# Moving the value projection of a hybrid encoder kernel out of its attention tiles into the Fourier stage

## The diff under test

The spectral stage now scales each tile by its norm while casting it (`dve_xb`), transposes it with TensorE and the identity (`pe_T`), and uses the transposed tile for two projections: v (`pe_V`, eight matmuls of 384 columns) and u (`pe_proj`, eight of 392). The row DFT is a matmul of its own on u (`pe_G`), with an eviction of u before it (`dve_u`) and one of its result behind it (`act_d`). v is evicted by ScalarE, stored to DRAM in pairs of tiles (`v_store`), and read back by a DMA for each main tile (`sp_vr`). The v projection and its eviction in the main tiles are gone; what stood around them keeps its order. v's weights are loaded as float32 at the start and scaled by VectorE. The first four hT are transposed by TensorE at the end of the spectral stage (`pe_Tp`), and so are abT and FT of tile 0; VectorE or ScalarE evicts them. Several buffers and weight loads are placed anew.

```diff
+    vd = nc.dram_tensor("vd", [16384, 384], BF16).ap()
...
         def pe_T(pe, u):
-            v = u // 2
-            pe.wait_ge(a_cb, v + 1)
-            pe.wait_ge(a_f1, u + 1)
-            W(pe, a_ht, 2 * u - 2)
-            for h in range(2):
-                for c in range(4):
-                    mm = pe.matmul(bk[2 * (u % 2) + h][:, c * 128:(c + 1) * 128], lhsT=XB[v % 2][:, u % 2, (4 * h + c) * 128:(4 * h + c + 1) * 128], rhs=F1S[u % 4], start=True, stop=True)
-                mm.then_inc(a_T, 1)
+            pe.wait_ge(a_cb, u + 1)
+            W(pe, a_ht, u - 1)
+            for k in range(8):
+                mm = pe.transpose(out=bkT[u % 2][:, k, :], in_=XB[u % 3][:, k * 128:(k + 1) * 128], identity=ident)
+            mm.then_inc(a_T, 1)
+
+        def pe_V(pe, u):
+            a = NPJ[u]
+            pe.wait_ge(a_ht, u + 1)
+            if a == 0:
+                pe.wait_ge(s_wv, 8)
+                pe.wait_ge(p_we, 16)
+            W(pe, a_ve, a)
+            for k in range(8):
+                mm = pe.matmul(bk[4][:, 0:384], lhsT=HS[u % 2][:, k, :], rhs=Wv[:, k, :], start=(k == 0), stop=(k == 7))
+            mm.then_inc(a_v, 1)
 
         def pe_proj(pe, u):
             a = NPJ[u]
-            pe.wait_ge(a_ht, 2 * u + 2)
-            W(pe, a_d, a - 1)
-            if a == 0:
-                pe.wait_ge(p_we, 16)
+            W(pe, a_u, a - 1)
             for k in range(8):
-                mm = pe.matmul(bk[4 + a % 2][:, 0:392], lhsT=HS[u % 2][:, k, :], rhs=Wp[:, k, :], start=(k == 0), stop=(k == 7))
+                mm = pe.matmul(bk[2 + a % 2][:, 0:392], lhsT=HS[u % 2][:, k, :], rhs=Wp[:, k, :], start=(k == 0), stop=(k == 7))
             mm.then_inc(a_pj, 1)
 
+        def pe_G(pe, u):
+            a = NPJ[u]
+            pe.wait_ge(a_u, a + 1)
+            W(pe, a_d, a)
+            pe.wait_ge(s_f1, 32)
+            pe.matmul(bk[5][:, 0:392], lhsT=F1['p' if u < 64 else 's'], rhs=US[a % 2], start=True, stop=True).then_inc(a_g, 1)
+
+        def pe_Tp(pe, f):
+            pe.wait_ge(m_xn, f + 1)
+            if f < 2:
+                pe.wait_ge(a_ht, NTILE - 1 + f)
+            else:
+                pe.wait_ge(m_hp[f % 2], 1)
+            for k in range(8):
+                mm = pe.transpose(out=bkT[f % 2][:, k, :], in_=XQ[f][:, k * 128:(k + 1) * 128], identity=ident)
+            mm.then_inc(m_tp, 1)
...
             for u in range(NTILE):
                 if u + 1 < NTILE:
                     pe_T(pe, u + 1)
+                else:
+                    pe_Tp(pe, 0)
+                if not IS_MEM[u]:
+                    pe_V(pe, u)
+                if u >= 1 and not IS_MEM[u - 1]:
+                    pe_G(pe, u - 1)
+                if u == NTILE - 1:
+                    pe_Tp(pe, 1)
                 if not IS_MEM[u]:
                     pe_proj(pe, u)
                 elif u % 2:
                     pe_kv(pe, (u - 64) // 2)
                 if u in TILE_OF:
                     pe_unit2(pe, TILE_OF[u])
+            pe_Tp(pe, 2)
+            pe_G(pe, NTILE - 1)
+            pe_Tp(pe, 3)
...
+        def act_v(act, u):
+            a = NPJ[u]
+            w = a // 2
+            act.wait_ge(a_v, a + 1)
+            W(act, s_vs[w % 4], 16 * (w // 4))
+            act.activation(out=VS[w % 4][:, a % 2, :], in_=bk[4][:, 0:384], func=AF.Copy).then_inc(a_ve, 1)
+
+        def v_store(act, w):
+            act.wait_ge(a_ve, 2 * w + 2)
+            c0 = 2 * (w % 32)
+            act.dma_start(out=vd_c['ps'[w // 32]][:, c0:c0 + 2, :], in_=VS[w % 4]).then_inc(s_vs[w % 4], 16)
 
         def act_d(act, u):
             a = NPJ[u]
             w = a // 2
-            act.wait_ge(a_pj, a + 1)
+            act.wait_ge(a_g, a + 1)
             W(act, s_gs[w % 3], 16 * (w // 3))
-            act.activation(out=GS[w % 3][:, a % 2, :], in_=bk[4 + a % 2][:, 0:392], func=AF.Copy).then_inc(a_d, 1)
+            act.activation(out=GS[w % 3][:, a % 2, :], in_=bk[5][:, 0:392], func=AF.Copy).then_inc(a_d, 1)
+
+        def act_hp(act, f):
+            act.wait_ge(m_tp, f + 1)
+            act.wait_ge(a_cb, NTILE)
+            act.activation(out=HT[f].rearrange("p k t -> p (k t)"), in_=bkt[f % 2], func=AF.Copy).then_inc(m_hp[f % 2], 1)
...
-        def dve_cast(dve, v):
-            dve.wait_ge(s_x[v % 4], 16 * (v // 4 + 1))
-            W(dve, a_T, 4 * v - 4)
-            dve.tensor_copy(out=XB[v % 2], in_=X2[v % 4]).then_inc(a_cb, 1)
-
-        def dve_f1(dve, u):
+        def dve_xb(dve, u):
             v = u // 2
             dve.wait_ge(a_rs, v + 1)
-            W(dve, a_T, 2 * u - 6)
-            dve.tensor_scalar(out=F1S[u % 4], in0=F1[TAB(u)], scalar1=SA[v % 4][:, u % 2:u % 2 + 1], scalar2=None, op0=ALU.mult).then_inc(a_f1, 1)
+            W(dve, a_T, u - 2)
+            dve.tensor_scalar(out=XB[u % 3], in0=X2[v % 4][:, u % 2, :], scalar1=SA[v % 4][:, u % 2:u % 2 + 1], scalar2=None, op0=ALU.mult).then_inc(a_cb, 1)
 
         def dve_H(dve, u):
-            W(dve, a_pj, NPJ[u - 1] if u >= 1 else 0)
-            for h in range(2):
-                dve.wait_ge(a_T, 2 * u + h + 1)
-                src = bk[2 * (u % 2) + h].rearrange("p (k t) -> p k t", k=4)
-                if IS_MEM[u]:
-                    mi = (u - 64) // 2
-                    if mi == 2:
-                        dve.wait_ge(k_pe, 4)
-                    dve.tensor_tensor(out=MT[mi % 2][:, 4 * h:4 * h + 4, (u % 2) * 128:(u % 2) * 128 + 128], in0=src, in1=gmm_t[:, 4 * h:4 * h + 4].unsqueeze(2).broadcast_to([128, 4, 128]), op=ALU.mult).then_inc(a_ht, 1)
-                else:
-                    dve.tensor_copy(out=HS[u % 2][:, 4 * h:4 * h + 4, :], in_=src).then_inc(a_ht, 1)
+            dve.wait_ge(a_T, u + 1)
+            if IS_MEM[u]:
+                mi = (u - 64) // 2
+                if mi == 2:
+                    dve.wait_ge(k_pe, 4)
+                dve.tensor_tensor(out=MT[mi % 2][:, :, (u % 2) * 128:(u % 2) * 128 + 128], in0=bkT[u % 2], in1=gmm_t.unsqueeze(2).broadcast_to([128, 8, 128]), op=ALU.mult).then_inc(a_ht, 1)
+            else:
+                W(dve, a_pj, NPJ[u - 1] if u >= 1 else 0)
+                dve.tensor_copy(out=HS[u % 2], in_=bkT[u % 2]).then_inc(a_ht, 1)
+
+        def dve_u(dve, u):
+            a = NPJ[u]
+            dve.wait_ge(a_pj, a + 1)
+            W(dve, a_g, a - 1)
+            dve.tensor_copy(out=US[a % 2], in_=bk[2 + a % 2][:, 0:392]).then_inc(a_u, 1)
+
+        def dve_hp(dve, f):
+            dve.wait_ge(m_tp, f + 1)
+            dve.tensor_copy(out=HT[f], in_=bkT[f % 2]).then_inc(m_hp[f % 2], 1)
...
+            dve_xb(dve, 0)
+            dve_xb(dve, 1)
+            dve.wait_ge(s_const, 32)
+            dve.wait_ge(s_wvs, 16)
+            for k in range(8):
+                dve.tensor_scalar(out=Wv[:, k, :], in0=WVS[:, k, :], scalar1=gn_t[:, k:k + 1], scalar2=None, op0=ALU.mult).then_inc(s_wv, 1)
             dve_H(dve, 0)
             for u in range(NTILE):
-                if u % 2 == 0 and u + 2 < NTILE:
-                    dve_cast(dve, (u + 2) // 2)
-                if u + 2 < NTILE:
-                    dve_f1(dve, u + 2)
                 if u + 1 < NTILE:
                     dve_H(dve, u + 1)
+                else:
+                    dve_hp(dve, 0)
+                if u + 2 < NTILE:
+                    dve_xb(dve, u + 2)
+                if not IS_MEM[u]:
+                    dve_u(dve, u)
...
             if br == 0:
-                pe.wait_ge(m_ft, 16 * (i + 1))
+                if i == 0:
+                    pe.wait_ge(m_ft0, 1)
+                W(pe, m_ft, 16 * i)
                 a_, w_, nkc = FT, Wf, 3
             else:
-                pe.wait_ge(m_abt, 16 * (i + 1))
+                if i == 0:
+                    pe.wait_ge(m_ab0, 1)
+                W(pe, m_abt, 16 * i)
...
-                pe_branch(pe, i, 2)
+                if i == 0:
+                    pe.wait_ge(m_abn, 1)
+                    pe.wait_ge(m_abc, 1)
+                    for kc in range(5):
+                        mm = pe.transpose(out=bkt[BX][:, kc * 128:(kc + 1) * 128], in_=AB[:, kc * 128:(kc + 1) * 128], identity=ident)
+                    mm.then_inc(m_p0, 1)
+                else:
+                    pe_branch(pe, i, 2)
...
-                if F:
-                    if i < 0:
-                        W(pe, m_v, f)
-                    mm8(pe, BS[0][0], 384, HT[f % 5], OFF['v']).then_inc(m_vp, 1)
...
+                    for tau in taus:
+                        pe.wait_ge(m_vr[tau % 4], 16 * (tau // 4 + 1))
                     for hh in range(6):
                         for x, tau in enumerate(taus):
                             pt = P5[:, (hh % 2) * 3 + hh // 2, :] if x == 4 else PN[:, hh % 2, 3 * x + hh // 2, :]
                             mm = pe.matmul(bk[BS[1][1]][:, hh * 65:(hh + 1) * 65], lhsT=pt, rhs=VR[tau % 7][:, hh, :], start=(x == 0), stop=(x == len(taus) - 1))
                     mm.then_inc(m_pv, 1)
+                    if n == 0:
+                        pe.wait_ge(m_fx, 1)
```

(150 more changed lines are left out.)

43 lines of the change are left out of this document (19 added, 24 removed).

## The program it belongs to

```python
h = rmsnorm(x, g_norm);  z = h @ w_in                    # (B, S, 5888)
u_f, gate_f, qkv_na, gate_na, q_ca, gate_ca, g_merge = split(z)
y_f  = (Re(FFT2(u_f over positions and group channels)) * silu(gate_f)) @ w_f_out
y_na = (neighbourhood_attention(q, k, v, rpb) * silu(gate_na)) @ w_na_out   # 6 heads of 64: v has 384 columns
y_ca = (memory_attention(q_ca, k_mem, v_mem) * silu(gate_ca)) @ w_ca_out
merged = sum_b sigmoid(g_b) * y_b
out = rmsnorm(x + merged @ w_out, g_final)
```

## The kernel as it stood

| | |
|---|---|
| median of 3 runs | 4145.51 us (4133.93 to 4452.38) |
| profiled execution, time | 4136.42 us |
| profiled execution, span of the slowest core | 4134.7 us |
| granted TensorE clock, mean of each core | 0.988 to 0.990 |
| TensorE matmul busy | 3943.6 us (95%) |
| VectorE / ScalarE busy | 2542.5 us (61%) / 1877.0 us (45%) |
| DMA | 462.58 MB |

### One profiled run, no edit

How to read it: one execution, slowest core, us unless ns; L and a number is a source line. 1 busy time by engine, 2 the same in 40 slices (tenths; PEclk the granted TensorE clock), 3 DMA queues, 4 the chain that set the end, 5 groups by cost and what they waited for, 6 DMA issues and landing times.

```text
span 4134.7 us, 102920 instructions; the slowest of 8 cores (4116.6 to 4134.7 us)
## 1 busy us (share of the span) xinstructions
PE 3943.6 (95%) x34880; PEld 2330.3 (56%) x34880; DVE 2542.5 (61%) x4641; ACT 1877.0 (45%) x3796; POOL 343.6 (8%) x596
## 2 busy tenths in 40 slices
PE   6776699999999999999999999999999999999998
PEld 4443455555555555555555555555555555555554
DVE  6766356666666666666656666656666666666664
ACT  5545244444444444444444444444444444444442
POOL 2212300000000000000000000000000000000000
PEclk9988899999999999999999999999999999999999
DMA  8999944443443444434434334334334334334332
GB/s 237 282 274 300 161 104 100 94 107 88 109 98 89 107 95 102 104 91 106 91 82 97 89 83 96 85 85 94 84 88 94 84 91 92 82 93 91 80 83 60
DMA packets 571511, 462.58 MB, mean 112 GB/s; under 512 B 461504, under 2 KB 504704, under 8 KB 562432
## 3 DMA queue, kind: packets, MB, share of 16 engines
q1 hardware_dynamic: 525952, 352.02, 37.7%
q0 software_dynamic: 31088, 84.70, 7.3%
q10 hardware_dynamic: 13968, 19.27, 1.3%
HBM read 279.19 MB, written 93.59 MB: 90 GB/s over the span
## 4 chain that ended last, share of the span: by engine, by line
PE 87%; DMA 7%; DVE 2%; issue 2%; ACT 1%; POOL 1%; SPq 1%; DVEq 0%; ACTq 0%; POOLq 0%
PE ps L781 46%; PE ps L787 11%; PE ps L812 10%; PE ps L840 10%; PE ps L956 3%; PE ps L822 3%; DMA gc<-gd_p 2%; DMA gd_p<-gs 2%; PE ps L387 1%; DMA abT<-ab 1%; PE ps L862 1%; PE ps L835 1%; DMA Wf<-w_in 1%; PE ps L432 1%; ACT junk L511 0%
## 5 line engine op out<-in xcount | busy, mean ns | idle before, releaser
L781 PE MATMUL ps<-Win,hT 128*128 128x512 bf16 (+2 forms) x10240 | 2089.4, 353 | 5.8 <-DVE xl L1149 4.5
L781 PEld LDWEIGHTS ps<-Win,hT 128*128 128x128 bf16 x10240 | 953.2, 98 | 845.2 <-issue 36.5
L1074 DVE SCALAR_TENSOR_TENSOR tr<-tr,ps 128x512 f32<-128x512 f32 x512 | 352.0, 687 | 684.4 <-PE ps L812 524.0
L787 PE MATMUL ps<-hT,Win 128*128 128x128 bf16 x8192 | 502.6, 220 | 7.7 <-DMA hT<-xq 7.3
L787 PEld LDWEIGHTS ps<-hT,Win 128*128 128x128 bf16 x8192 | 473.2, 98 | 39.4 <-issue 9.3
L840 PE MATMUL ps<-Wo,mT 128*128 128x512 bf16 x2048 | 487.2, 381 | 6.8 <-DMA mT<-mrg 5.8
L977 ACT ACTIVATE tr<-ps 128x512 f32<-128x512 f32 x512 | 306.9, 599 | 142.6 <-PE ps L781 122.6
L977 ACT ACTIVATE ta<-ps 128x512 f32<-128x512 f32 x256 | 153.2, 599 | 444.1 <-PE ps L781 444.1
L840 PEld LDWEIGHTS ps<-Wo,mT 128*128 128x128 bf16 x2048 | 200.8, 98 | 251.3 <-issue 11.5
L1019 ACT ACTIVATE Pn<-ps 128x512 bf16<-128x512 f32 x512 | 260.0, 588 | 8.3 <-PE ps L822 8.3
L1074 DVE SCALAR_TENSOR_TENSOR ta<-ta,ps 128x512 f32<-128x512 f32 x256 | 174.7, 682 | 129.8 <-ACT ta L977 121.5
(11 more groups left out here) (114 smaller groups left out, 4558.9 us busy)
## 6 DMA issues: line engine op xcount, KB each, us to landing
x<-xp SPq DMA_DIRECT2D x32, 1024.0 KB, 11.1
x<-xs SPq DMA_DIRECT2D x32, 1024.0 KB, 15.4
xl<-xp SPq DMA_DIRECT2D x64, 512.0 KB, 3.9
yp<-xl POOLq DMA_DIRECT2D x64, 512.0 KB, 3.5
xe<-xs SPq DMA_DIRECT2D x64, 512.0 KB, 4.2
xl<-xs SPq DMA_DIRECT2D x64, 512.0 KB, 3.9
ys<-xl POOLq DMA_DIRECT2D x64, 512.0 KB, 3.3
xe<-xp SPq DMA_DIRECT2D x60, 512.0 KB, 4.2
```

Of the source, the lines that this page charges most:

```text
L781: mm = pe.matmul(bk[bank][:, 0:n_], lhsT=h[:, k, :], rhs=Win[k][:, col:col + n_], start=(k == 0), stop=(k == 7))
L787: mm = pe.matmul(bk[bank][:, ch * 128:(ch + 1) * 128], lhsT=Win[k][:, col + ch * 128:col + (ch + 1) * 128], rhs=h[:, k, :], start=(k == 0) ...
L1074: dve.scalar_tensor_tensor(out=dst, in0=dst, scalar=1.0, in1=bk[BY], op0=ALU.add, op1=ALU.mult).then_inc(m_m, 1)
```

## On the chip

Run time went up by 2.4%.

The changed kernel takes 4239.7 us against 4140.0 us before (medians of 4 runs each); the ratio is 1.0245, with a 95% interval of 1.0218 to 1.0271. It is slower by about 100 us. Executions in which the cores of a die ran at a lowered TensorE clock (one in each of the medians above) are left out of the ratio and of the comparisons of times; two of the experiments were profiled only in that condition, and from them a stretch at the full clock is read.

A forecast was written before the change was run, and what follows sets the result against it. The prediction took TensorE to bound the main stage, and to set the spectral stage's pace after the change. From 4145 us, minus 25 (main stage), plus 70 (spectral stage), minus 20 (passage), it forecast 4170 us, range 4095 to 4225.

The forecast's parts named there:

- That v only fills TensorE's wait for VectorE's sum into xl: Main tiles, before gf: v only filled a 1.14 us wait; 0.15 to 0.3 us a tile come free, about 25 us.
- That nothing in the main stage gets longer: Main stage: the sum has only the 25 us returned there and no term for anything taking longer.
- The spectral stage, +70 us: Spectral stage: TensorE wants 3.85 us where a tile takes 3.3; 0.55 times 134 tiles adds about 70 us.
- DMA's 45 us would hide under the matmuls: Spectral stage: v's 12.6 MB at 280 GB/s take 45 us, under the same time as TensorE's added work.
- TensorE's added work alone sets the growth: Spectral stage: TensorE's demand of 3.85 us a tile sets the 70 us; DMA alone would ask less.
- The passage, -20 us: Passage between the stages: hT, FT and abT without DMA should return about 20 us.
- The way to a slower end, 4240 us: Spectral stage pays 70 and 45 us without overlap, xl's wait takes all v's time: 4240 us; over 2% slower, chance 0.16.
- The way to a faster end, 4045 us: Main tiles: VectorE, rid of v's eviction, reaches xl earlier, freeing 150 us: about 4045 us; over 2% faster, chance 0.17.

## Looking back

### Why the prediction was wrong

The forecast was 4170 us within 4095 to 4225, "no change"; measured were 4239.7 us, 2.45% slower. The main cause is that v's 1.30 us per main tile bought nothing when removed, since they stood in a wait of the same length, while the spectral stage, which received v, grew by 96 us, from 395.5 to 491.0. With v simply deleted from the unchanged main tiles the kernel kept 99.8% of its time. In the changed kernel TensorE waits 145.5 us for VectorE to empty the bank that gf, the Fourier branch's gate, writes, and with gf in another bank the main stage lost 165.5 us and the kernel took 4078 us, 1.8% less than the kernel before on the same chip.

The prediction had the mechanism of the main stage, and missed on three terms of its sum. The main stage was to return 25 us and took 10 more, a miss of 35; the passage between the stages was to return 20 and returned 1, a miss of 19; the spectral stage was to cost 70 and cost 96, of which an earlier start gave 8 back, a miss of 18. Together these are 72 us, about the distance from 4170 to 4240.

- *That v only fills TensorE's wait for VectorE's sum into xl (the output product's second half, added to the residual), so that 25 us come free.* Right in kind; the size was off. The prediction ended the wait where VectorE's sum ends (1.14 us after v's first matmul), but the next matmul starts 0.15 us later, which makes 1.29 us, and v took 1.30 us, not up to 1.5. It had divided the 4.49 us of a row of 24 matmuls by three, but only two of the three batches are of 384 columns (1.30 us each); the third is the sixth merge gate's, of 512 columns (1.73 us), and the remaining 0.16 us are the last result's way. Deleting v from the kernel before gave 8 us; in the changed kernel without stores and loads the main stage gave 0. The trace before held a sign of it: in three late main tiles that project no v, TensorE already waited 1.13 us each for the same sum.
- *That nothing in the main stage gets longer.* This step failed. It left out v's way back from DRAM. With stores and loads deleted the main stage is 3586.9 us, as before (3587.0); with them 3597.3. In the main tiles, waits for abT, a tile that DMA transposes, rose from 3.0 us in 5 times to 14.8 us in 29 on the slowest core.
- *The spectral stage, +70 us.* This term was mis-sized by its baseline. 3.3 us a tile was 437 us over 134 tiles, which counts the first 35 us, when no tile was worked on. From the first transpose the tiles took 395.5 / 134 = 2.95 us. TensorE's demand afterwards was forecast as 3.85 us; measured were 491.0 / 134 = 3.66, so both were too high, the baseline by more. That DMA's 45 us would hide under the matmuls is borne out: without v's stores and loads the stage was 5.5 us shorter, or 14 against the same stage on that run's chip. That TensorE's added work alone sets the growth is not: keeping one of v's eight matmuls gave 25 us (31 on its chip), and without matmuls and stores 47 us remained, together with 42 us of waits for u's eviction. How much of those 47 us is that chain, and how much the row DFT's own matmul, was not tried.
- *The passage, -20 us.* This step failed: 99.1 us before, 98.3 after. The transposes by TensorE removed waits for the first of the transposed tiles hT, FT and abT (8.9 and 8.4 us the longest). New ones took their place: 11.8 us for q's eviction, behind a memset that now follows the weight loads (11.7 us also without v's stores), 6.6 us for the first value tile from DRAM, 6.3 us for hT, 3.6 us for fb.
- *The way to a slower end, 4240 us, if stores and matmuls add up and the wait takes all of v's time.* Its number is the measured one, by luck: the wait does take all of v's time, yet matmuls and stores overlap (25 and 5.5 us alone, 48 together), and the rest is growth that it did not name.
- *The way to a faster end, 4045 us, if VectorE got to xl earlier.* It did not: rid of v's eviction, VectorE started the sum as before, right behind the merge and 2.19 us behind the start of the output product. The freed time came only from not waiting for the sum at all.

The slices of the page before show TensorE at 9 in all of the main stage but its last slice, and from 1500 to 4100 us it was busy for 2592 of 2600 us. The Trainium skill, in "Perfetto Trace Analysis", section "Identifying the Most-Contended Engine", says that matmul busy time does not measure how close TensorE is to its roofline. This case agrees, and in a further way: of a TensorE that was 99.7% busy, 1.30 us a tile could be deleted for 0.2% of the time.

The Trainium skill, in "Perfetto Trace Analysis", section "Matmuls", says that independent matmul groups should rotate through the PSUM banks, so that the emptying of one overlaps the next group. The run with gf in its own bank agrees: the wait of 1.15 us a tile is gone, and the main stage is 165.5 us shorter.

### What to carry to other kernels

A busy engine's work may be filler: before moving an operation away, delete it alone and look at what its successor waits for; here v was worth 0.2% until gf had another bank. Look also for places where the trace already lacks that work, as at the end of a loop. Covering the wait with other work (the sixth merge gate's matmuls) helped nothing, and most likely because it delayed the operation that the next engine's chain hangs on. With that gate moved ahead of gf in the kernel before, where v still stood, the kernel took 4.0% longer. The freed slot had to be used to start that operation earlier. Divide a stage's time by its tiles from the first tile's start on, and count the trip through memory and every new eviction in the chain on the side that receives the work.

### What the runs showed of the hardware

A matmul that waits for VectorE to have read its PSUM bank started 0.15 us after VectorE's instruction ended: 0.145 to 0.147 us in all 126 waits for the sum into xl after the change (2007.95 to 2008.10 is one), and 0.147 in the three long ones before it. These 0.15 us decided whether v's removal was worth something. A batch of eight matmuls with 384 columns took 1.30 us from its start to the next batch's at the full clock (0.162 us each), and one with 512 columns 1.73 us (0.216 each), while the profile shows 1.46 and 1.89 us as their lengths, since the last result's way is in them. For the same reason the view of waits showed 1.15 us where gf was delayed by 1.29: 145.5 us of waiting stood for 166 us of delay, and the main stage lost 165.5 when the wait was removed.

TensorE's granted clock was 0.93 over the spectral stage before, where it was busy 73%, and 0.97 after, busy 92%; with seven eighths of v's matmuls away it was 0.83 between 300 and 400 us, at a busy share of 65%. So part of what the added matmuls cost seems to have come back as clock; no run held the one fixed and changed the other.
